# Mamba-style SSD plus RG-LRU block on eight cores: order of norm transposes and in-projection, one B/C weight transfer, four x buffers, and a channel-layout convolution followed by transposes

## The diff under test

The in-projection of a 512-token group now begins only when its tiles are transposed, and the meta tokens of all six channel tiles form one unit at the end; before, the six meta units came first. B and C weights of both groups come in one 512-column transfer (before, two 128-column transfers per group), the load of the z weights waits for the twelfth normalised tile, and x has four buffers instead of three. All channels are convolved by channel; SiLU and bias are applied by ScalarE into `pre` in place (B and C into their own tiles), from the last token group to the first. TensorE then transposes x and B of each 128-token chunk (five 128x128 blocks) into one PSUM bank, and VectorE copies the bank to a 640-wide row of `xb_all`. The row of bias values and its matmuls are gone. The diff, cut to its core:

```diff
-        XU = [(ct, o, n) for (o, n) in GRP for ct in range(6)]
-        UT_NEED = [1, 5, 9, 13, 17]
+        XU = [(ct, gi) for gi in range(1, 5) for ct in range(6)] + [None]
         NX = len(XU)
-        CUN = [(ct, gi) for ct in (4, 5) for gi in range(5)]
+        def x_ready(u, i):
+            return u < NX and i > 4 * (XU[u][1] if XU[u] else 4)
...
-        CONV = [[("bc", u) for u in range(10)] + [("tok", c, part) for c in range(17) for part in range(2)], []]
+        CT_ORDER = (4, 5, 0, 1, 2, 3)
+        TRS = [(), (16, 15, 14, 13), (12, 11, 10, 9), (), (8, 7, 0, 1, 6, 5, 2, 3, 4)]
+        TR_ORDER = [c for cl in TRS for c in cl]
+        CONV = [[], []]
         zleft = list(range(1, 17))
-        for cu in CONV[0]:
-            CONV[1].append(cu)
-            if zleft:
-                CONV[1].append(("z", zleft.pop(0)))
+        for gi, cl in zip((4, 3, 2, 1, 0), TRS):
+            for ct in CT_ORDER:
+                for g in range(2):
+                    CONV[g].append(("cv", ct, gi))
+                if zleft:
+                    CONV[1].append(("z", zleft.pop(0)))
+            for c in cl:
+                for g in range(2):
+                    CONV[g].append(("tr", c))
...
# SyncE: x loads
-            for i in range(3, 17):
-                sp.wait_ge(s_ub, i - 2)
+            load_x(3)
...
+            for i in range(4, 17):
+                sp.wait_ge(s_ub, i - 3)
                 load_x(i)
...
# GpSimd: weights
-                for half, col in ((0, C_B), (1, C_C)):
-                    pool.dma_start(out=w_bc[:, :, half * 128:(half + 1) * 128],
-                                   in_=w_in[:, col + g * 128: col + (g + 1) * 128].rearrange("(kc p) n -> p kc n", p=128)
-                                   ).then_inc(s_wbc[half], 16)
+            pool.dma_start(out=w_bc, in_=w_in[:, C_B:C_B + 512].rearrange("(kc p) n -> p kc n", p=128)).then_inc(s_wbc, 16)
...
-            load_z(0)
-            pool.dma_start(out=cbrow_bf, in_=cb_s_row[0:1, :]).then_inc(s_k[7], 16)
...
+            pool.wait_ge(s_ub, 12)
+            load_z(0)
...
# TensorE: in-projection unit
             def x_unit(u):
-                ct, o, n = XU[u]
...
+                if XU[u]:
+                    ct, gi = XU[u]
+                    units = [(ct, 0) + GRP[gi]]
...
+                    pe.wait_ge(s_uT, 4 * gi + 1)
                 else:
-                    pe.wait_ge(s_wbc[ct - 4], 16)
-                pe.wait_ge(s_uT, UT_NEED[u // 6])
+                    units = [(ct, ct * 16, 0, 16) for ct in range(6)]
...
# TensorE: convolution
-                elif e[0] == "bc":
-                    ct, gi = CUN[e[1]]
+                else:
+                    ct, gi = e[1], e[2]
                     o, n = GRP[gi]
                     for k in range(4):
                         mm = pe.matmul(P[bk][:, 0:n], lhsT=diag_s[:, ccg, k, :], rhs=pre[:, ct, o + k: o + k + n], start=k == 0, stop=k == 3)
-                else:
-                    c, part = e[1], e[2]
-                    for j in (range(4) if part == 0 else (4,)):
-                        for k in range(4):
-                            pe.matmul(dst, lhsT=pre[:, j, o + k: o + k + n], rhs=diag_s[:, ccg, k, :], start=k == 0, stop=False)
-                        mm = pe.matmul(dst, lhsT=ones_bf[0:1, 0:n], rhs=cbrow_bf[0:1, ccg * 128:(ccg + 1) * 128], start=False, stop=True)
+            def conv_transposes(g, c):
+                n, o, t = tn(c), toff(c), TR_ORDER.index(c)
+                gi = (c + 3) // 4
+                pe.wait_ge(s_cv, 30 * g + (4 - gi) * 6 + 6)
+                if t >= 2:
+                    pe.wait_ge(s_xb, 17 * g + t - 1)
+                for j in range(5):
+                    src = pre[:, j, 3 + o: 3 + o + n] if j < 4 else BT[:, o:o + n]
+                    tr = pe.transpose(out=Pb[6 + t % 2][:n, j * 128:(j + 1) * 128], in_=src, identity=ident_bf[:, :])
+                tr.then_inc(s_ctr, 1)
...
# VectorE, ahead of each group's chunk loop
+                for t, c in enumerate(TR_ORDER):
+                    n = tn(c)
+                    dve.wait_ge(s_ctr, 17 * g + t + 1)
+                    dve.tensor_copy(out=xb_all[:n, c, :], in_=Pb[6 + t % 2][:n, 0:640]).then_inc(s_xb, 1)
...
# ScalarE
-                    act.activation(out=dst[:, o:o + n], in_=P[bk][:, 0:n], func=AF.Silu, bias=cbcol[:, ccg:ccg + 1]).then_inc(s_bc, 1)
-                else:
-                    if part == 0:
-                        act.activation(out=xs_all[:n, c, :], in_=P[bk][:n, :], func=AF.Silu).then_inc(s_cev, 1)
-                    else:
-                        act.activation(out=btm_all[:n, c, :], in_=P[bk][:n, 0:128], func=AF.Silu).then_inc(s_cev, 1)
+                    dst = pre[:, ct, 3 + o: 3 + o + n] if ct < 4 else (BT if ct == 4 else CT)[:, o:o + n]
+                    act.activation(out=dst, in_=P[bk][:, 0:n], func=AF.Silu, bias=cbcol[:, ccg:ccg + 1]).then_inc(s_cv, 1)
```

More of the change, by code:

```diff
@@ L42, in build @@
     cb_s_col = din("cb_s_col", [128, 12])
-    cb_s_row = din("cb_s_row", [1, 1536])
     dt_bias = din("dt_bias", [1, 16])
@@ L105, in build @@
         w_x = carve(M_YS + 16 * KB, [128, 8, 512], BF16)
-        w_bc = carve(M_YS + 24 * KB, [128, 8, 256], BF16)
-        nw1_bc = carve(M_YS + 28 * KB, [128, 1024], F32)
+        w_bc = carve(M_YS + 24 * KB, [128, 8, 512], BF16)
         zs = carve(M_ZS, [128, 16, 512], BF16)
+        nw1_bc = carve(M_ZS + 12 * KB, [128, 1024], F32)
         w_z = [carve(M_LW, [128, 8, 512], BF16), carve(M_C2, [128, 8, 512], BF16)]
@@ L122, in build @@
         junk_a = carve(M_LW + 17 * KB, [128, 512], BF16)
-        xts = [carve(M_XS + i * 4 * KB, [128, 1024], F32) for i in range(3)]
-        ubs = [carve(M_XS + 12 * KB + i * 2 * KB, [128, 1024], BF16) for i in range(2)]
-        xs_all = carve(M_XS, [128, 17, 512], BF16)
+        xts = [carve(M_XS + i * 4 * KB, [128, 1024], F32) for i in range(4)]
+        ubs = [carve(M_LW + 16 * KB, [128, 1024], BF16), carve(M_LW + 12 * KB, [128, 1024], BF16)]
+        xb_all = carve(M_XS, [128, 17, 640], BF16)
+        xs_all = xb_all[:, :, 0:512]
+        btm_all = xb_all[:, :, 512:640]
         M_BT = M_XS + 17408
-        btm_all = carve(M_BT, [128, 17, 128], BF16)
         BT = carve(M_BT + 4352, [128, T], BF16)
@@ L223, in build @@
         s_nw1 = sem("nw1_in")
-        s_x = [sem("x_in%d" % i) for i in range(3)]
+        s_x = [sem("x_in%d" % i) for i in range(4)]
         s_wx = [sem("w_x_in%d" % i) for i in range(2)]
-        s_wbc = [sem("w_bc_in%d" % i) for i in range(2)]
+        s_wbc = sem("w_bc_in")
         s_wz = [sem("w_z_in%d" % i) for i in range(2)]
@@ L238, in build @@
         s_zs = sem("zs_written")
-        s_k = [sem("const_in%d" % i) for i in range(8)]
+        s_k = [sem("const_in%d" % i) for i in range(7)]
         s_dtc_pool = sem("dt_pool_const")
@@ L244, in build @@
         s_diag = sem("diag_s_written")
[L245 to L248, removed]
+        s_cvmm = sem("conv_mm")
+        s_cv = sem("conv_written")
+        s_ctr = sem("conv_transposed")
+        s_xb = sem("xb_written")
         s_xw = sem("xw_ready")
@@ L366, in build, with xb_done @@
         assert FILL[0][15][1][-1] == N1 - 1 and FILL[1][15][1][-1] == NL - 1
-        CONV = [[("bc", u) for u in range(10)] + [("tok", c, part) for c in range(17) for part in range(2)], []]
+        CT_ORDER = (4, 5, 0, 1, 2, 3)
+        TRS = [(), (16, 15, 14, 13), (12, 11, 10, 9), (), (8, 7, 0, 1, 6, 5, 2, 3, 4)]
+        TR_ORDER = [c for cl in TRS for c in cl]
+        CONV = [[], []]
         zleft = list(range(1, 17))
-        for cu in CONV[0]:
-            CONV[1].append(cu)
-            if zleft:
-                CONV[1].append(("z", zleft.pop(0)))
+        for gi, cl in zip((4, 3, 2, 1, 0), TRS):
[7 more added lines that the diff above has]
+                    CONV[g].append(("tr", c))
+        RING = [[e for e in CONV[g] if e[0] != "tr"] for g in range(2)]
+        def xb_done(g, c):
+            return 17 * g + TR_ORDER.index(c) + 1
         GU = [(cc, gi) for cc in range(8) for gi in range(1, 5)]
         def conv_done(g, e):
[L379 to L382, removed]
+            if e[0] == "cv":
+                return s_cv, 30 * g + (4 - e[2]) * 6 + CT_ORDER.index(e[1]) + 1
             return s_zs, 16 * g + e[1]
@@ L391, in load_x @@
                 srcd = meta[:, :] if i == 0 else x[(i - 1) * 128: i * 128, :]
-                sp.dma_start(out=xts[i % 3][:tn(i)], in_=srcd).then_inc(s_x[i % 3], 16)
+                sp.dma_start(out=xts[i % 4][:tn(i)], in_=srcd).then_inc(s_x[i % 4], 16)
             load_x(0)
@@ L442, in _, with load_xw @@
         def _(pool):
-            def load_x_bc(g):
+            def load_xw(g):
                 for half in range(2):
@@ L460, in load_lru @@
                 pool.dma_start(out=wsc[use % 3], in_=w_in[:, c0:c0 + 256].rearrange("(kc p) n -> p kc n", p=128)).then_inc(s_wl[use % 3], 16)
-            load_x_bc(0)
+            load_xw(0)
```

(115 more changed lines are left out.)

12 lines of the change are left out of this document (3 added, 9 removed).

## What the kernel has to compute

```python
h = concatenate([meta, x], axis=1)
u = rmsnorm(h, norm1_w)
proj = u @ w_in                       # 1024 x 4624
z, xbc, dt_raw, g_lru, x_lru = split(proj)
# ssd mixer: xbc has 1024 x channels, 256 B channels, 256 C channels, two groups
xbc = silu(causal_dwconv(xbc, conv_w, conv_b))   # 4 taps per channel
xs, b_in, c_in = split(xbc)
dt = softplus(dt_raw + dt_bias)
... chunked scan over 128-token chunks: C B^T, decays, states, y ...
y_ssd = rmsnorm per group of (y * silu(z))
y_lru = rglru_mixer(g_lru, x_lru)
h = h + concatenate([y_ssd, y_lru]) @ w_out
u = rmsnorm(h, norm2_w)
h = h + (silu(u @ w_gate) * (u @ w_up)) @ w_down
return rmsnorm(h, final_norm_w)[:, 16:]
```

## Baseline

| | before |
|---|---|
| time, median of 3 (range) | 1300.61 us (1298.7 to 1301.09) |
| profiled execution, its own time | 1298.89 us |
| its span on the slowest core | 1297.4 us |
| spans of the eight cores | 1289.9 to 1297.4 us |
| TensorE busy | 1165.4 us, 90% of the span |
| VectorE busy | 576.5 us, 44% |
| ScalarE busy | 482.0 us, 37% |
| GpSimd busy | 310.1 us, 24% |
| chain that ended last | TensorE 82%, VectorE 5%, issue 5%, ScalarE 4%, DMA 3% |

### One profiled run, no edit

The page is one execution under the profiler, slowest core; times in us unless marked ns, Lnnn a source line. Parts: engine busy times, 40 slices in busy tenths (PEclk is TensorE's granted clock), DMA queues, the critical chain, the costliest instruction groups (busy, mean ns, idle before and its releaser), DMA issues.

```text
span 1297.4 us, 19943 instructions; the slowest of 8 cores (1289.9 to 1297.4 us)
## 1 busy us (share of the span) xinstructions
PE 1165.4 (90%) x6874; PEld 568.4 (44%) x6874; DVE 576.5 (44%) x767; ACT 482.0 (37%) x870; POOL 310.1 (24%) x285
## 2 busy tenths in 40 slices
PE   1889999989999999777757999999999999989886
PEld 1435565544655545233323444444444444434332
DVE  2544017740067730388973555234323333334555
ACT  3535436664356653678842334110111111011221
POOL 9601018830178731155560000000000000000000
PEclk9989989999999999878978999999999999999888
DMA  9424200000211265000004822800700080001111
GB/s 174 139 65 50 34 1 2 2 1 1 34 18 21 31 130 115 1 0 1 1 1 134 183 81 36 127 1 1 122 1 1 6 141 1 1 6 60 65 66 65
DMA packets 44816, 62.29 MB, mean 48 GB/s; under 512 B 9632, under 2 KB 34208, under 8 KB 44720
## 3 DMA queue, kind: packets, MB, share of 16 engines
q0 software_dynamic: 33072, 28.87, 16.1%
q1 hardware_dynamic: 11648, 32.14, 7.4%
HBM read 81.49 MB, written 8.39 MB: 69 GB/s over the span
## 4 chain that ended last, share of the span: by engine, by line
PE 82%; DVE 5%; issue 5%; ACT 4%; DMA 3%; POOL 1%; DVEq 0%; ACTq 0%; POOLq 0%; SPq 0%
PE P L1038 12%; PE P L1014 12%; PE P L1022 12%; PE P L876 4%; PE P L947 4%; PE P L728 4%; PE P L756 4%; PE P L956 4%; PE P L632 4%; PE P L625 4%; PE P L712 3%; DMA arena<-w_in 2%; PE P L757 2%; DVE arena L1260 2%; PE P L909 2%
## 5 line engine op out<-in xcount | busy, mean ns | idle before, releaser
L1038 PE MATMUL P<-arena 128*128 128x512 bf16 x704 | 168.2, 397 | 15.0 <-DVE arena L1347 14.4
L1593 ACT ACTIVATE arena<-P 128x512 f32<-128x512 f32 x88 | 52.2, 597 | 334.4 <-PE P L1014 334.4
L1014 PE MATMUL P<-arena 128*128 128x512 bf16 x704 | 166.3, 379 | 0.0
L1022 PE MATMUL P<-arena 128*128 128x512 bf16 x704 | 166.3, 379 | 0.0
L1339 DVE TENSOR_TENSOR arena<-arena,P 128x512 bf16<-128x512 f32 x88 | 60.2, 688 | 226.1 <-PE P L1022 222.8
L1038 PEld LDWEIGHTS P<-arena 128*128 128x128 bf16 x704 | 67.4, 101 | 113.2 <-issue 53.0
L1347 DVE TENSOR_TENSOR arena<-arena,P 128x512 f32<-128x512 f32 x128 | 87.2, 686 | 55.8 <-PE P L1038 55.8
L1022 PEld LDWEIGHTS P<-arena 128*128 128x128 bf16 x704 | 68.9, 98 | 83.0
L1014 PEld LDWEIGHTS P<-arena 128*128 128x128 bf16 x704 | 68.7, 98 | 82.6 <-issue 0.7
L603 POOL DMA_DIRECT2D arena<-w_gate x4 | 3.7, 920 | 346.5 <-PE P L1038 225.2
L625 PE MATMUL P<-arena 128*128 128x512 bf16 (+1 forms) x240 | 51.0, 368 | 24.3 <-DMA arena<-w_in 18.2
(11 more groups left out here) (197 smaller groups left out, 1849.4 us busy)
## 6 DMA issues: line engine op xcount, KB each, us to landing
arena<-x SPq DMA_DIRECT2D x32, 512.0 KB, 4.4
out<-arena SPq DMA_DIRECT2D x16, 512.0 KB, 2.6
arena<-w_in POOLq DMA_DIRECT2D x12, 512.0 KB, 8.1
arena<-w_out SPq DMA_DIRECT2D x8, 512.0 KB, 7.0
arena<-w_gate POOLq DMA_DIRECT2D x2, 1536.0 KB, 15.8
arena<-w_up POOLq DMA_DIRECT2D x2, 1536.0 KB, 24.3
arena<-w_down POOLq DMA_DIRECT2D x2, 1536.0 KB, 30.8
arena<-w_gate POOLq DMA_DIRECT2D x2, 1280.0 KB, 14.5
```

The costliest lines, as they stand in the source:

```text
L1014: mm = pe.matmul(P[bg][:, :], lhsT=wgs[sl][:, kc, f * 128:(f + 1) * 128], rhs=u2T[:, kc, tg * 512:(tg + 1) * 512], start=kc == 0, stop=kc ...
L1022: mm = pe.matmul(P[bu][:, :], lhsT=wus[sl][:, kc, f * 128:(f + 1) * 128], rhs=u2T[:, kc, tg * 512:(tg + 1) * 512], start=kc == 0, stop=kc ...
L1038: mm = pe.matmul(P[4 + dh][:, :], lhsT=hb[:, f, j * 128:(j + 1) * 128], rhs=wds[sl][:, f, dh * 512:(dh + 1) * 512], start=f == 0, stop=f = ...
```

## Expected

TensorE in program order was taken to bound the start and both convolutions; gains of about 7, 16 and 16 us, 39 us off 1300.6, gave 1262 us. The forecast was 1263 us, range 1250 to 1277.

## Measured

Run time went down by 3.0%.

The change takes the kernel from 1300.61 us to 1260.24 us, a ratio of 0.9695 with a 95% interval of [0.9676, 0.9714].

The account below looks back on a forecast made before the run.

Parts of the forecast that it names:

- The convolution, forecast at 16 us a group: Convolution stages of groups 0 and 1: about 35 us instead of 51 in group 0, 16 us gained; another 16 in group 1.
- a sum for the new one: Group 0 convolution: 24 large units, 20.7 us, under 1 us for meta ones, plus transposes at VectorE's pace; about 35 us together.
- TensorE full: Old group 0 convolution, 136.67 to just before 187.64 us: all 51 us taken as time in which TensorE is full.
- The 640-wide copy: VectorE's copy of a chunk's five transposes in the convolution: about 0.83 us, twice the transposes in front of it.
- the last nine chunks: End of the convolution: with two banks, these chunks' transposes go at VectorE's pace, about 8 us.
- the two earlier batches of four chunks: Transposes earlier in the convolution: each batch of four costs TensorE about 2.6 us.
- The start, forecast at 7 us: Kernel start: first full in-projection unit at about 28 us instead of 36.29, 8 us gained, 1.3 given back, about 7 remain.
- the pace afterwards is unchanged: In-projection after its first full unit: keeps its former pace, so about 7 us of the start's gain remain.
- The closing meta unit: End of the in-projection: a meta unit of 48 matmuls gives back 1.3 us of the start's 8 us.
- The prediction's way to a slower kernel: In-projection held 10 us longer, lower clock doubling some 20 us of matmuls per chunk loop: about 1319 us; slower given 0.04.

## Afterwards

### Why the prediction held in time and not in cause

**Main cause.** The gain came from getting rid of the 170 matmuls that added the bias, 85 in each group's convolution, with operands of a single row. In the kernel before, each cost about 0.26 us, since four tap matmuls and a bias matmul took 0.49 us, while an unbroken stream of taps took 0.057 us each. Taken out alone, they made the kernel 46 us faster (1297.9 to 1252.4 us), more than the whole change; kept in number but written with 128 rows, ones against a tile that is zero below its first row, they left it at 1262.8 us instead of 1299.3 us, within 3 us of the whole change. The new convolution has no bias matmul, because by channel the bias is an operand of ScalarE's activation.

**The convolution, forecast at 16 us a group, measured 16.8 and 17.2 us.** The size was right and the reasoning named the wrong thing. The prediction compared the whole old stretch of 51 us with a sum for the new one: 24 wide units of four 512-column matmuls, plus transposes at VectorE's pace. That sum, 35 us, came out within 1 us of the 34.2 us measured, so the difference was right, too. But it read the old stretch as "TensorE full" and never asked why four 128-wide matmuls and a bias took 0.49 us. TensorE's busy share of 100% hid it: the modelled ends of the matmuls cover the gaps, and only the distance between starts, or the idle time of the weight loads (13.6 us around one-row loads, 0.1 us without them), shows them. The Trainium skill, "TensorE: Matmul & The Clock Gate", section "Back-to-back issue gap", gives 56 ns as the isolated gap of a 128-wide matmul, which the stream without bias matmuls agrees with (57 ns); its sustained figure of 81 ns it does not. The same page of the Trainium skill, section "LDWEIGHTS (loading the stationary operand)", says that the time of a weight load depends on its columns and not on its rows; the loads agree (90 and 98 ns), but by that rule alone a one-row matmul would cost what a tap does, and it cost nearly five times as much. The measurement decides. The prediction also puts the start of group 1's convolution at 283.18 us, which is a later unit of it; by TensorE's starts it was 279.8 us on that core. No sum uses that start.

**The layout itself, to which the sum gave the gain, costs time.** With full-row bias matmuls and B transposed instead of convolved a second time, x convolved by token took 29.7 us in group 0 and the kernel 1253.7 us; the channel layout with transposes and the same old start took 33.8 us and 1266.7 to 1268.5 us. Per column the wide matmuls are hardly cheaper: 0.86 us for four of 512 columns is 0.42 ns a column, 0.057 us for one of 128 is 0.44 ns. That small gain is more than given back by 85 transposes a group and the waits for their copies.

**Two terms of the convolution's sum were mis-sized and nearly cancelled, which is luck.** The 640-wide copy was put at 0.83 us, from an fp32 copy of 512 values that took 0.694 us (plain scaling would give 0.87 us), and measured 0.488 us; so the transposes of the last nine chunks took about 6 us instead of 8 and the two earlier batches of four chunks about 1.9 us each instead of 2.6. Against that, another 2 us of scores, states and segments lie between the last transposes and the chunk loop's first in-projection unit, which the sum left out.

**The start, forecast at 7 us, brought 4 to 5 us on the median core.** The first unit did start 8.3 us earlier, at 27.4 us where 28 was forecast. The step that failed is "the pace afterwards is unchanged": the in-projection became 3.4 us longer. The closing meta unit accounts for 1.2 us of it, as forecast. On seven cores the trace names the weight transfer for a wait of 0.8 to 1.7 us ahead of the fifth unit, so the doubled B and C transfer came a little late. Most of the rest is the clock. On four of the eight cores it was 0.90 on average over the in-projection, where all eight had 0.92 before. On the two profiled cores the share below full clock is 0.10 x 68.6 against 0.08 x 63.5 us, so by estimate 1.8 us more went to the lower clock. On three others it fell once in dt and z instead, which took 38.4 us there at a clock of 0.956, where the other cores and the kernel before took 36.7 us. Why the clock fell where it did is open. In the total, 3 us less at the start and 2 us more in the convolutions than forecast partly made up for each other, 40.4 us measured against 39.

**On the metric the start alone brought nothing.** With the new start on the old convolution the ratio was 0.9997 [0.9986, 1.0007]. The median core gained 3.7 us, but the time is that of the slowest core, and three of the eight cores in the profiled execution took 2 to 3 us longer in the out-projection and over 1 us longer in the feed-forward part, at a lower mean clock. Why these three is open. The kernel before had three cores with the longer out-projection as well, but two of them were shorter in the feed-forward part. Together with the new convolution the start seems worth more, 1260.2 us against 1266.7 to 1268.5 us without it, but that rests on two executions of the latter; on the median core the step is 5.7 us (1259.8 to 1254.1 us).

**The rival mechanisms.** The prediction's way to a slower kernel was a B and C transfer that holds the in-projection 10 us longer, and transposes in stop-and-go that leave TensorE at its lower clock for some 20 us of matmuls in each chunk loop. A late transfer was real, at 0.8 to 1.7 us instead of ten. A lower clock was real too: in the first 8 us of the group 1 loop it was 0.68 to 0.80 on the eight cores, where all had 1.00 before, and the loop lost 1.4 us, not tens. That the transposes caused it is not shown: in the kernel with full-row bias matmuls and only one transpose per chunk, seven of the eight cores had 0.79 there as well, and the loop took 100.2 us. In group 0 there was little to lose, since the clock was already down there before: 0.62 to 0.65 in the first 8 us of the loop, and 0.58 to 0.70 after the change.

### What to carry to other kernels

A matmul of one row in the middle of a stream of full-row matmuls can cost several times what its columns would take: compare the distance between starts, with and without it, or look for idle weight loads, before calling a busy TensorE full. If a bias has to be added by matmul, pad its rows with zeros to the shape of the neighbours, or give it to the engine that evicts. When a large rewrite removes several things at once, take each away alone: here one edit to the bias matmul was worth nine tenths of the rewrite.

### What the runs showed of the hardware

- A 1x128 by 1x128 matmul between 128x128 ones cost 0.26 us, the same with 128 rows 0.055 us. That its weight load does not overlap the neighbours' matmuls fits the idle time of the loads (13.6 us against 0.1 us); the traces do not show the rule behind it.
- TensorE's granted clock in the first 8 us of the chunk loop was 0.63 behind a convolution with one-row bias matmuls, which the profile shows as busy throughout, 0.79 behind one without bias matmuls, and 1.00 behind one with full-row bias matmuls; the loop took 92.3, 90.9 and 90.1 us. What sets it is open.
- Four matmuls of 512 columns took 0.86 us and one of 128 columns in an unbroken stream 0.057 us: 0.42 and 0.44 ns a column.
- A VectorE copy of 640 bf16 values out of PSUM took 0.488 us, of 512 fp32 values 0.694 us.
